# Weights converted at their first use, and another schedule for the background decode

## The diff under test

The conversions from DRAM to DRAM are taken out. `load_w` at the first use of a block converts it by a DMA from the f32 weight into `wbuf` on GpSimd's queue and stores it from there to `wscr`; later uses load it from `wscr` as before. The interval of background units becomes 6, 8, 14 and 6 for tiles 0 to 3. Tile 0 drops its slots after attention, tile 3 begins background work (four slots) after its attention, and the flush uses four slots, for which it gathers anew.

```diff
-BG_US = 7.0
+BG_US = {0: 6.0, 1: 8.0, 2: 14.0, 3: 6.0}
...
-    def conv_w(bid, src2d):
-        pool_dma(lambda e: e.dma_start(out=wscr[bid], in_=src2d), w=["wscr%d" % bid])
-    for blk in range(4):
-        conv_w(blk, w_in_d[blk].rearrange("p k c -> p (k c)"))
...
-    for blk in range(2):
-        conv_w(4 + blk, w_out_d[blk].rearrange("p k c -> p (k c)"))
-    for grp in range(11):
-        conv_w(6 + grp, w_up_d[grp].rearrange("p a k c -> p (a k c)"))
-    for blk in range(8):
-        conv_w(17 + blk, w_down_d[blk].rearrange("p k c -> p (k c)"))
...
     def bg_begin(tile):
-        slots = {0: [1, 2, 3], 1: [2, 3], 2: [3]}.get(tile, [])
+        slots = {0: [1, 2, 3], 1: [2, 3], 2: [3], 3: [0, 1, 2, 3], 99: [0, 1, 2, 3]}.get(tile, [])
...
-        while bgstate["site"] >= BG_US:
-            bgstate["site"] -= BG_US
+        per = BG_US.get(tile, 20.0)
+        while bgstate["site"] >= per:
+            bgstate["site"] -= per
             if not bg_emit_one():
                 break
 
     def bg_flush():
+        bg_begin(99)
         while bgq:
-            if not bgsched["slots"]:
-                bgsched["slots"] = [3]
             if not bg_emit_one():
-                u = next(v for v in bgq if v[0] == "pages")
-                slot = bgsched["slots"][-1]
-                bg_gather(u[1], u[2], slot)
-                bgsched["inflight"] = [(u, slot)]
+                raise RuntimeError("bg flush stuck")
...
-        if not samp:
+        if (not samp) and t < 3:
             bg_begin(t)
...
-            sp_dma(lambda e: e.dma_start(out=wflat, in_=wscr[bid]), r=["wscr%d" % bid], w=["wbuf%d" % i])
+            if bid not in converted:
+                converted.add(bid)
+                pool_dma(lambda e, i=i: e.dma_start(out=wbuf[i][:], in_=dsrc), w=["wbuf%d" % i])
+                sp_dma(lambda e: e.dma_start(out=wscr[bid], in_=wflat), r=["wbuf%d" % i], w=["wscr%d" % bid])
+            else:
+                sp_dma(lambda e: e.dma_start(out=wflat, in_=wscr[bid]), r=["wscr%d" % bid], w=["wbuf%d" % i])
             return i
...
+        if (not samp) and t == 0:
+            bgsched["slots"] = []
+            bgsched["inflight"] = []
+        if (not samp) and t == 3:
+            bg_begin(3)
         mkeys = ["mixin%d" % k for k in range(KC)]
         for blk in range(2):
             wi = load_w(w_out_d[blk], 4 + blk)
```

## The computation

```python
def layer(x, c, pos0, pool_prefix, conv_prefix, k_past, v_past, ...):
    mod = jax.nn.silu(c) @ w_ada + b_ada            # 1024 -> 6 x 1024
    sh1, sc1, gt1, sh2, sc2, gt2 = [m[:, None] for m in jnp.split(mod, N_MOD, axis=-1)]
    h = rmsnorm(x, g_pre_mix) * (1 + sc1) + sh1
    z = h @ w_in                                    # 1024 -> pool 512 | q 512 | k 512 | v 512
    y_pool, pool_state = pool_mix(u_pool, pool_prefix, pos0, w_pool, pool_scale)
    k_all = k if k_past is None else jnp.concatenate([k_past, k], axis=1)
    v_all = v if v_past is None else jnp.concatenate([v_past, v], axis=1)
    o = causal_attention(q, k_all, v_all, pos0, rel_bias, lam)   # 4 heads, difference of two softmax maps
    o = rmsnorm(o, g_head) * (1.0 - lam_init)
    mix = jnp.concatenate([y_pool, o.reshape(B, T, ATTN_WIDTH)], axis=-1) @ w_out
    x = x + gt1 * rmsnorm(mix, g_post_mix)
    h2 = rmsnorm(x, g_pre_ffn) * (1 + sc2) + sh2
    up, conv_state = causal_dwconv(h2 @ w_up, conv_prefix, conv_w, conv_b)   # 1024 -> 5632, width 3
    gate, val = jnp.split(up, 2, axis=-1)
    f = (jax.nn.gelu(gate, approximate=True) * val) @ w_down                # 2816 -> 1024
    return x + gt2 * rmsnorm(f, g_post_ffn), k, v, pool_state, conv_state
```

## Baseline

| what | us |
|---|---|
| measured time, median of 3 runs | 2805.47 (2802.25 to 2814.03) |
| the profiled execution's own time | 2803.43 |
| its span on the slowest core (core 0) | 2801.9 |
| first w_ada wait in the chain of work that ended last | 77.11 |
| chain reaches tile 0's input transfer (`xT_p`) | 440.27 |
| next tiles' input transfers in the chain | 976.67, 1508.97, 2092.24 |
| chain reaches part B's first load (`sb_wbuf<-wscr`) | 2650.16 |
| from the FFN's pre-norm reciprocal to its post-norm reciprocal in the chain, tiles 0 to 3 | 227.9, 222.0, 223.9, 198.7 |

### Profiler output for the unedited kernel

One profiled execution on the slowest core, in us unless ns is written; L12 is line 12 of the kernel. 1 busy time (PEld: TensorE's weight loads), 2 busy tenths in 40 slices (PEclk: granted clock), 3 DMA queues, 4 the chain that ended last, 5 costly groups with the idle time before them and its releaser, 6 DMA issues.

```text
span 2801.9 us, 26417 instructions; the slowest of 8 cores (2785.9 to 2801.9 us)
## 1 busy us (share of the span) xinstructions
PE 1461.6 (52%) x7702; PEld 558.8 (20%) x7702; DVE 943.6 (34%) x1418; ACT 1013.7 (36%) x2095; POOL 342.8 (12%) x374
## 2 busy tenths in 40 slices
PE   0110040544467455735772588546655897483554
PEld 0110010211133221112331212112222111131243
DVE  0010010154554213545523123355422123482252
ACT  0000010223576122336742233356613443482262
POOL 0100011111022312111221311102100000000000
PEclk9985575755688865567886755668876555696755
DMA  8999949422266852323676523225533000037434
GB/s 109 152 134 123 113 31 124 86 65 50 71 136 136 189 142 79 58 60 75 148 177 158 136 42 49 55 66 121 123 141 110 18 1 0 30 121 46 165 139 154
DMA packets 103281, 275.37 MB, mean 98 GB/s; under 512 B 31647, under 2 KB 36767, under 8 KB 84804
## 3 DMA queue, kind: packets, MB, share of 16 engines
q0 software_dynamic: 42816, 111.30, 28.2%
q1 hardware_dynamic: 60324, 162.37, 19.9%
HBM read 365.65 MB, written 45.48 MB: 147 GB/s over the span
## 4 chain that ended last, share of the span: by engine, by line
PE 35%; DMA 18%; ACT 17%; DVE 14%; issue 10%; another core or an unknown queue 3%; POOL 2%; SPq 1%; ACTq 1%; DVEq 0%; POOLq 0%
DMA sb_wbuf<-wscr 7%; PE ps_mm L833 6%; PE ps_st L695 4%; PE ps_mm L791 4%; PE ps_mm L553 4%; ACT sb_U L797 3%; DVE sb_rstd L468 3%; DMA sb_xT<-xT_p 2%; PE ps_mm L762 2%; PE ps_accO L722 2%; PE ps_mm L722 2%; DMA sb_wbuf<-w_ada_l 2%; ACT sb_yv L801 2%; PE ps_accL L724 2%
## 5 line engine op out<-in xcount | busy, mean ns | idle before, releaser
L791 PE MATMUL ps_mm<-sb_hT,sb_wbuf 128*128 128x512 bf16 (+1 forms) x1760 | 422.4, 406 | 105.3 <-ACT sb_U L796 48.2
L308 POOL DMA_INDIRECT sb_KVb<-kvcache_l,sb_idx x276 | 271.4, 983 | 1258.8 <-PE ps_misc L339 875.6
L791 PEld LDWEIGHTS ps_mm<-sb_hT,sb_wbuf 128*128 128x128 bf16 x1760 | 179.9, 114 | 334.0 <-issue 226.6
L460 PE MATMUL ps_ssp<-sb_sqb,sb_ones_b 128*128 128x512 bf16 (+1 forms) x116 | 54.5, 481 | 347.2 <-ACT sb_sqb L458 346.9
L833 PE MATMUL ps_mm<-sb_gT,sb_wbuf 128*128 128x512 bf16 (+1 forms) x880 | 187.0, 376 | 77.6 <-DMA sb_wbuf<-wscr 64.0
L804 DVE SCALAR_TENSOR_TENSOR sb_yv<-sb_U,sb_params,sb_yv 128x512 f32<-128x512 f32 (+1 forms) x220 | 147.8, 672 | 160.8 <-ACT sb_yv L801 69.6
L553 PE MATMUL ps_mm<-sb_hT,sb_wbuf 128*128 128x512 bf16 (+1 forms) x480 | 111.9, 404 | 132.0 <-DMA sb_wbuf<-wscr 83.5
L695 PE MATMUL ps_st<-sb_qT,sb_KVb 64*128 64x512 bf16 (+1 forms) x320 | 172.4, 541 | 0.0
L801 ACT ACTIVATE sb_yv<-sb_U,sb_params 128x512 f32<-128x512 f32 (+1 forms) x220 | 161.6, 734 | 0.1
L807 DVE SCALAR_TENSOR_TENSOR sb_yv<-sb_U,sb_params,sb_yv 128x512 f32<-128x512 f32 (+1 forms) x220 | 147.7, 671 | 23.6 <-DVE sb_yv L804 0.9
L797 ACT ACTIVATE sb_U<-ps_mm 128x512 f32<-128x512 f32 (+1 forms) x220 | 117.5, 534 | 103.2 <-PE ps_mm L791 81.5
(11 more groups left out here) (144 smaller groups left out, 1876.1 us busy)
## 6 DMA issues: line engine op xcount, KB each, us to landing
sb_wbuf<-wscr SPq DMA_DIRECT2D x125, 1024.0 KB, 7.1
sb_wbuf<-w_ada_l POOLq DMA_DIRECT2D x12, 1024.0 KB, 16.8
wscr<-w_up_l POOLq DMA_DIRECT2D x11, 1024.0 KB, 90.3
wscr<-w_down_l POOLq DMA_DIRECT2D x8, 1024.0 KB, 186.2
sb_xT<-xT_p SPq DMA_DIRECT2D x4, 2048.0 KB
yT_p<-sb_xT SPq DMA_DIRECT2D x32, 256.0 KB
sb_KVb<-kvcache_l,sb_idx POOLq DMA_INDIRECT x276, 6.1
wscr<-w_in_l POOLq DMA_DIRECT2D x4, 1024.0 KB, 42.3
```

Of the source, the lines that this page charges most:

```text
L308: pool_dma(lambda e, n=n, blk=blk: e.indirect_dma_start(out=KVb[:, blk, :], out_offset=None, in_=kv_d, in_offset=bass.IndirectOffsetOnAxis ...
L791: last = e.matmul(mm[b][:, 0:Wt], lhsT=wupv[:, pr, kc, a * 128:(a + 1) * 128], rhs=hT[:, kc, 0:Wt], start=(kc == 0), stop=(kc == KC - 1))
```

## Timing with the edit

New time over old: 0.9394, so faster.

The changed kernel took 2647.67 us (median of 10 runs; 2641.76 to 2691.54) against 2819.29 us for the kernel before in 10 runs (2802.25 to 2841.68). The ratio is 0.9394, with a 95% interval of 0.9365 to 0.9422. Three of the ten runs, at 2686 us and above, were slow ones with a lower granted clock on one die, and the ratio leaves them out. The profiled execution's span is 2649.1 us on its slowest core (core 6), against 2801.9.

What follows compares the result with a forecast made beforehand. The prediction took the kernel to be bound by its DMA engines where the change acts first, between 280 and 350 us. Its terms summed as 2805 - 230 + 25 - 20 + 55 = 2635 us, range 2560 to 2725.

Steps and rivals of the forecast that it cites:

- the main term: Before tile 0: only w_ada and four w_in blocks stand ahead, tile 0 normalizes near 255 instead of 485 us, 230 less.
- its terms for moving the decode: Background decode leaving tile 0's second half and thinning in tile 2, entering tile 3: about -50 and +30; flushing 11 units: +55.
- the late arrival of tile 0's input: Before tile 0: input comes only at 440 us, with a transfer of 41 us, told with the conversions queued ahead.
- Conversions hidden in tile 0 except w_down: Tile 0's FFN: w_up conversions stay hidden with three buffers, w_down's do not, about 25 us more.
- The forecast's strongest way to a slower kernel: Tile 0: each of 21 conversions exposed by 10 us, flush costs 80, gain 230: about 2850 us; slower given 0.05.
- Decode leaving tiles 0 to 2: Background decode leaves tile 0's second half and thins in tile 2: about -50 us.
- the yardstick: FFN times used to size moved decode: 199 us without it against 222 to 228 with it.
- Decode coming into tile 3: Background decode comes into tile 3's FFN: about +30 us.
- The flush: Before the sample's second part: 11 units flushed alone at 7 to 8 us each, partly under the last norm, adding 55 us.

Runs made afterwards that it cites:

- the conversion alone: Changed kernel with the kernel before's background schedule (a unit for every 7.0 in tiles 0 to 2), blocks converted at first use: 2759.99 us, ratio 0.9851.
- the schedule alone: Changed kernel with its new background schedule kept, but all 25 blocks converted up front as before: 2842.43 us, ratio 1.0162.

## Afterwards

### Why the prediction came out right, and where its terms were off

The forecast was 2635 us (2560 to 2725), and the kernel took 2647.67. The direction and the main term held. That the sum came within 13 us is luck: its terms for moving the decode were far too small on both sides and cancelled, and one condition of the gain was not seen.

The main cause of the outcome: the conversions of 21 weight blocks (w_out, w_up, w_down) no longer run ahead of the first prompt tile. Before, TensorE waited 194 us for w_in blocks that had long been converted, because their loads, and the small stores in front of the last of them, shared DMA engines that the other conversions kept 0.98 busy; one load of 1 MB took 48 us. After, TensorE doesn't wait for them, and tile 0 begins 213.6 us earlier in the profiles (488.9 to 275.3 us). That the 21 blocks were most of it was tried: with the four w_in blocks converted up front again and only the others at first use, tile 0 begins at 305.5 us, 30 us later than after the change and 183 earlier than before. The 30 us are the price of the four blocks themselves, which slowed a setup load in front of the w_ada product: it takes 38 to 46 us in the three kernels here that convert them up front, and 9 to 12 in the five others.

The forecast said 230 us for this, and pictured it a little differently. It had all 25 conversions standing in one queue ahead of what the first part needs; the loads of w_in ran on another queue, and it was the DMA engines that they shared. It put w_ada's end at 120 us and w_in's 35 us later; they came at 106 and 173 us, and the rest took 102 us, about as long as before (104), as it had said. It also counted the late arrival of tile 0's input, a transfer of 41 us, among the signs of the conversions. With the conversions gone ScalarE still waits 68 us for that input (62 before), so this part of the idle time is none of theirs, and the change leaves it.

What the forecast missed is that the gain is kept in full only if background decode leaves tile 0's FFN, or no longer stands in the way of the loads there. It summed the two parts of the change as if they were independent. With the conversion alone the kernel gains 1.5% (2760 us), with the schedule alone it loses 1.6% (2842 us), and together they gain 6.1%. The reason lies on GpSimd, whose program holds both the converting loads and the gathers of pages, in one order. With decode in tile 0's FFN each converting load stood behind gathers that waited for a decode unit on TensorE, and that unit stood behind the matmuls that waited for the load before. TensorE waited 162 us for converting loads in an FFN of 389 us, with the DMA engines 0.65 busy. This was shown by moving the loads two blocks earlier in the program, which moved the same blocks and ran the same units: TensorE's waits for them fell to 23 us and the FFN to 295. With decode stopped for that FFN, as the change does, it is 185. The Trainium skill, "DMA: Bandwidth & Descriptors", section "SWDGE vs HWDGE vs iDMA", says that a DMA that changes the type has to be issued from GpSimd. The trace agrees as far as it goes: all converting transfers of the changed kernel are on GpSimd's queue (37 of weight blocks, one of `w_pool`, 296 gathers of pages), and no run tried another engine.

The terms, one by one:

- Conversions hidden in tile 0 except w_down, about 25 us. Right, and in the way that was forecast: that FFN takes 185.3 us with conversions and without decode, and 158.0 with neither, so 27 us. The w_up part takes 95 us in both; the w_down blocks come 9.5 us apiece with the DMA engines 1.00 busy, close to the forecast's 7.1 + 3 us of load and store. The forecast's strongest way to a slower kernel, all 21 landings exposed, would have added 210; decode beside the conversions comes nearest to it (161 us more than the kernel before had in that FFN).
- Decode leaving tiles 0 to 2, about 50 us gained. Too small: tile 0's FFN gains 70 us from it (227.9 to 158.0 with the schedule alone), tile 2 49, tile 1 9, so 128. The step that failed is the yardstick. The forecast took tile 3's FFN of 199 us as one without decode, but 46 us of that is a wait of another kind, described below; without it 153 us are left, near the 158.0.
- Decode coming into tile 3, 30 us lost. Too small by the same yardstick: 14.5 us up to its FFN and 87.3 us in it (198.7 to 286.0), 101.8 for 17 page units with their finals. Of the 87.3, 14.4 are that other wait, which grew from 46.0 to 60.4 us, and 72.9 the decode.
- The flush, 55 us lost. The span behind tile 3's FFN grew by 66.9 us with eight page units and two finals in it: 10 units, where 11 had been forecast.

By the profiles: 213.6 + 49.5 + 9.3 + 49.1 - 14.5 - 87.3 - 66.9 = 152.8 us, the difference of the two spans (the 49.5 are 42.6 in tile 0's FFN, 70 less 27, and 6.9 in the rest of that tile). The decode moved out of tiles 0 to 2 and the decode put into tile 3 and the end were both undersized, and their errors (78 us one way, 72 and 12 the other) cancelled.

One other choice of intervals came out no better. With 5.5 and 6.0 in tiles 1 and 2, so that nothing is left for tile 3 or the flush, the kernel takes 2656.57 us: the third tile has one slot for pages, and there 16 more page units cost 8.3 us each, as much as the flush costs for its eight (66.9 / 8 = 8.4).

### What to carry to other kernels

Before work is moved to another time, read which engine's program it will share there and what that program waits for: here two streams of transfers issued by one engine held each other up through a third engine, with the DMA engines only 0.65 busy. A stretch that is to serve as "the same without X" has to be read for its own waits first. When two changes come together, their sum can hide that one is the condition of the other; running each alone shows it. A sum that comes out right should be checked term by term.

### What the runs showed of the hardware

At the end of tile 3's FFN the kernel before stores the last two columns of the convolution's input, 44 KB, as pieces of two floats (`conv_p`), and the next load of a weight block, issued 0.7 us after it, lands only 42.6 us later. For 43 us there isn't one matmul, with the DMA engines at 1.05 of their time and 31 GB/s. The load in the chain, the stretch, and what the DMA engines did in it:

```profile
2541.63 42.59 DMA sb_wbuf<-wscr
```

```profile
2541.00:2584.00 43.00, 0.00 (x0) 0.00 (x0) 2.67 (x4) 1.18 (x2) 0.00 (x0) 0.51 1.05 31
```

```profile
DMA packets 5823, 1.35 MB, mean 31 GB/s; under 512 B 5664, under 2 KB 5664, under 8 KB 5664
```

Nearly all packets are small. In the changed kernel, where gathers run at the same time, the same wait is longer. TensorE's wait for that load, before and after:

```profile
PE ps_mm L833 <- DMA sb_wbuf<-wscr: 46.0, 1, 46.0
```

```profile
PE ps_mm L830 <- DMA sb_wbuf<-wscr: 60.4, 1, 60.4
```

The Trainium skill, "DMA: Bandwidth & Descriptors", section "Specifications", puts the smallest transfer for full rate at 512 B; the trace agrees in direction, with 5664 of 5823 packets below it. The store is in both kernels, and no run changed it; so that it is the cause of the wait is read from the order and the packets, not shown by a run. The stores of the pooling state before tile 0, in pieces of 15 floats, stand in a stretch of the same look (69 us without a matmul, the DMA engines at 1.27 of their time and 90 GB/s), with gathers and loads beside them; there, too, no run took them away.
